# Attention steps regrouped around free units, and rotary embedding of both token tiles in one operation

### What does this kernel compute?

```python
def apply_rope(t, cos, sin):
    t1, t2 = jnp.split(t, 2, axis=-1)
    return jnp.concatenate([t1 * cos - t2 * sin, t2 * cos + t1 * sin], axis=-1)

def sliding_window_attention(h, positions, w_qkv, q_norm, k_norm, sinks, w_o):
    qkv = h @ w_qkv
    q, k, v = jnp.split(qkv, [2048, 2304], axis=-1)
    q, k = rms_norm(q, q_norm), rms_norm(k, k_norm)          # per head of 64
    cos, sin = rope_tables(positions)
    q, k = apply_rope(q, cos, sin), apply_rope(k, cos, sin)
    ...
    scores = einsum(q, k) * 64 ** -0.5                       # blocks of 128 queries, own and previous keys
    scores = where(valid, scores, -inf)
    m = maximum(max(scores), sink)
    p = exp(scores - m)
    probs = p / (sum(p) + exp(sink - m))
    return einsum(probs, v) @ w_o
```

### What was edited?

The attention steps of the first three chunks keep their number but are placed as four, then two units without a step, then two: units 21 to 24, 27, 28 and so on; the last chunk's six stay in a row, in units 45 to 50. The rotation of a query chunk is two calls in place of four: both halves' products with the sine for both token tiles in the unit after the projection's end, and the product with the cosine and the sum in the unit after that. Each operation covers both token tiles. ScalarE's square root for a chunk comes one unit earlier. The key rotation is joined in the same way, in the unit it had.

```diff
 def attend_slot(n):
-    return 21 + 8 * (n // 6) + n % 6
+    c, i = divmod(n, 6)
+    return 21 + 8 * c + i + (2 if c < 3 and i > 3 else 0)
...
-        q_root_at, q_turn = later(Q, 3), later(Q, 4)
+        q_root_at, q_turn = later(Q, 2), later(Q, 4)
...
-        def rotate_swap(src, tmp, n, nh, t):
-            v = src[:, t, :].rearrange("p (h e) -> p h e", e=64)
-            w = tmp[:, t, 0:nh * 64].rearrange("p (h e) -> p h e", e=64)
+        def rotate_swap(src, tmp, n, nh):
+            v = src[:, :, :].rearrange("p t (h e) -> p t h e", e=64)
+            w = tmp[:, :, 0:nh * 64].rearrange("p t (h e) -> p t h e", e=64)
             for h in range(2):
-                b = ropeB[n][:, t, h * 32:h * 32 + 32].unsqueeze(1).to_broadcast([P, nh, 32])
-                e = dve.tensor_tensor(w[:, :, h * 32:h * 32 + 32], v[:, :, 32 - h * 32:64 - h * 32], b, ALU.mult)
+                b = ropeB[n][:, :, h * 32:h * 32 + 32].unsqueeze(2).to_broadcast([P, 2, nh, 32])
+                e = dve.tensor_tensor(w[:, :, :, h * 32:h * 32 + 32], v[:, :, :, 32 - h * 32:64 - h * 32], b, ALU.mult)
             own.mark(e)
...
-        def rotate_sum(src, tmp, n, nh, t):
+        def rotate_sum(src, tmp, n, nh):
...
-            a = ropeA[n][:, t, :].unsqueeze(1).to_broadcast([P, nh, 64])
+            a = ropeA[n][:, :, :].unsqueeze(2).to_broadcast([P, 2, nh, 64])
             own.mark(dve.tensor_tensor(v, v, a, ALU.mult))
             own.wait()
             return dve.tensor_tensor(v, v, w, ALU.add)
...
-            for t in range(2):
-                rotate_swap(kraw, qtmp, "k", 4, t)
-                e = rotate_sum(kraw, qtmp, "k", 4, t)
-            e.then_inc(s.krope, 1)
+            rotate_swap(kraw, qtmp, "k", 4)
+            rotate_sum(kraw, qtmp, "k", 4).then_inc(s.krope, 1)
...
-        def query_rotation(c, piece):
-            t = piece // 2
-            if piece % 2 == 0:
-                rotate_swap(qraw[c % 2], qtmp, "q", 8, t)
-            elif t == 0:
-                own.mark(rotate_sum(qraw[c % 2], qtmp, "q", 8, t))
-            else:
-                rotate_sum(qraw[c % 2], qtmp, "q", 8, t).then_inc(s.qrope, 1)
+        def query_swap(c):
+            rotate_swap(qraw[c % 2], qtmp, "q", 8)
+        def query_sum(c):
+            rotate_sum(qraw[c % 2], qtmp, "q", 8).then_inc(s.qrope, 1)
...
-        q_pieces = [{u + (piece if c else 0): c for u, c in Q.items()} for piece in range(4)]
+        q_swap, q_sum = later(Q, 1), later(Q, 2)
...
-            for piece in range(4):
-                if u in q_pieces[piece]:
-                    query_rotation(q_pieces[piece][u], piece)
+            if u in q_swap:
+                query_swap(q_swap[u])
+            if u in q_sum:
+                query_sum(q_sum[u])
```

### What did one profiled run look like?

The page is one execution under the profiler, slowest core; times in us unless marked ns, Lnnn a source line. Parts: engine busy times, 40 slices in busy tenths (PEclk is TensorE's granted clock), DMA queues, the critical chain, the costliest instruction groups (busy, mean ns, idle before and its releaser), DMA issues.

```text
span 2736.8 us, 34678 instructions
## 1 busy us (share of the span) xinstructions
PE 2707.7 (99%) x13940; PEld 2301.3 (84%) x13940; DVE 1682.3 (61%) x2421; ACT 1366.9 (50%) x2032; POOL 0.2 (0%) x4
## 2 busy tenths in 40 slices
PE   8999999999999999999999999999999999999998
PEld 7778888888888888888888888888888888888886
DVE  6666566556655664565555655544568756785675
ACT  6665544344434455445444644444455535553554
POOL 0000000000000000000000000000000000000000
PEclk9999999999999999999999999999999999999999
DMA  6434666666666677668696565544556566656654
GB/s 227 124 100 155 181 190 187 198 184 192 189 196 190 182 184 199 157 150 181 189 194 220 174 184 187 191 146 157 184 178 207 183 207 178 199 183 202 185 185 146
DMA packets 256994, 495.54 MB, mean 181 GB/s; under 512 B 17201, under 2 KB 18481, under 8 KB 256322
## 3 DMA queue, kind: packets, MB, share of 16 engines
q1 hardware_dynamic: 256834, 493.33, 60.9%
HBM read 491.17 MB, written 2.10 MB: 180 GB/s over the span
## 4 chain that ended last, share of the span: by engine, by line
PE 96%; DVE 2%; ACT 1%; DMA 0%; issue 0%; SPq 0%; ACTq 0%
PE ps L446 29%; PE ps L435 16%; PE ps L437 16%; PE ps L436 16%; PE ps L451 15%; PE ps L425 1%; PE ps L517 1%; PE ps L620 1%; PE ps L681 1%; PE ps L662 1%; ACT sS L952 0%; PE ps L537 0%; DMA raw<-in_attn_w_qkv 0%; PE ps L586 0%; DVE wlo L1280 0%; DVE qraw L1402 0%
## 5 line engine op out<-in xcount | busy, mean ns | idle before, releaser
L862 ACT CAST whi<-raw 128x1024 fp32r<-128x1024 f32 x920 | 967.0, 1052 | 1231.6 <-PE ps L437 633.7
L1280 DVE TENSOR_TENSOR wlo<-raw,whi 128x1024 fp32r<-128x1024 f32 x920 | 1121.2, 1221 | 672.9 <-ACT whi L862 671.9
L446 PE MATMUL ps<-XA,whi 128*128 128x512 f32 x1792 | 449.2, 393 | 0.0
L446 PE MATMUL ps<-XC,whi 128*128 128x512 f32 x1664 | 416.9, 393 | 0.0
L435 PE MATMUL ps<-whi,XB 128*128 128x512 f32 x960 | 377.3, 393 | 0.0
L437 PE MATMUL ps<-whi,XB 128*128 128x512 f32 x960 | 374.1, 390 | 0.0
L436 PE MATMUL ps<-wlo,XB 128*128 128x512 f32 x960 | 374.0, 390 | 0.0
L446 PEld LDWEIGHTS ps<-XA,whi 128*128 128x128 f32 x1792 | 322.8, 189 | 57.7
L446 PEld LDWEIGHTS ps<-XC,whi 128*128 128x128 f32 x1664 | 299.7, 189 | 53.5
L435 PE MATMUL ps<-whi,XA 128*128 128x512 f32 x736 | 293.7, 399 | 3.5 <-DVE wlo L1280 3.5
L437 PE MATMUL ps<-whi,XA 128*128 128x512 f32 x736 | 288.0, 391 | 0.0
(11 more groups left out here) (227 smaller groups left out, 1892.0 us busy)
## 6 DMA issues: line engine op xcount, KB each, us to landing
raw<-in_w_up SPq DMA_DIRECT2D x176, 512.0 KB, 3.8
raw<-in_w_in SPq DMA_DIRECT2D x128, 512.0 KB, 4.8
raw<-in_ffn_w_gate SPq DMA_DIRECT2D x88, 512.0 KB, 4.1
raw<-in_ffn_w_up SPq DMA_DIRECT2D x88, 512.0 KB, 4.1
raw<-in_ffn_w_down SPq DMA_DIRECT2D x88, 512.0 KB, 4.3
raw<-in_w_down SPq DMA_DIRECT2D x88, 512.0 KB, 4.2
raw<-in_w_ckv SPq DMA_DIRECT2D x64, 512.0 KB, 3.9
raw<-in_attn_w_qkv SPq DMA_DIRECT2D x40, 512.0 KB, 3.9
```

Source lines behind the costliest of these rows:

```text
L446: pe.matmul(ps[:, b, :], whi[:, i, j, c], both, start=w.begin and j == 0, stop=False)
L862: act.copy(whi[:, u % NSPL, :, :], raw[:, u % NRAW, :, :]).then_inc(s.hi, 1)
L1280: dve.tensor_tensor(wlo[:, u % NSPL, :, :], raw[:, u % NRAW, :, :], whi[:, u % NSPL, :, :].bitcast(F), ALU.subtract).then_inc(s.lo, 1)
```

### What were the times without the change?

| | |
|---|---|
| median of 3 runs | 2736.11 us (2734.66 to 2736.24) |
| the profiled execution, its own time | 2738.12 us |
| span of its profile | 2736.8 us |
| TensorE (PE) busy | 2707.7 us, 99% |
| VectorE (DVE) busy | 1682.3 us, 61% |
| ScalarE (ACT) busy | 1366.9 us, 50% |
| granted TensorE clock, mean | 0.997 |
| DMA moved | 495.54 MB, mean 181 GB/s |

### What was expected?

TensorE was taken to bound the kernel, so only idle time and slow stretches could be won: 9.6 us of waits, perhaps half a microsecond staying, plus 3 us of clock, sum 12 us, giving 2724 us, between 2718 and 2732 us.

### What happened to the run time?

Faster: a run takes 0.52% less time than it did.

The changed kernel takes 2722.79 us (median of 6 runs, 2722.61 to 2723.36) against 2736.27 us for the kernel before, 13.5 us less; the ratio is 0.9948, 95% interval 0.9938 to 0.9959. The span of its profile is 2721.3 us, the mean granted clock 0.998.

The account below looks back on a forecast made before the run.

Parts of the forecast that it names:

- The waits go, 9.6 us: TensorE's waits for rotated queries (5.8 us), a value's low half (1.5) and a weight half (2.3) go; perhaps half a microsecond stays.
- Moved into units without an attention step, and ended a unit earlier: Later chunks' rotation leaves attention units 24 to 27 for step-free 25 and 26, ending before TensorE asks in unit 28.
- VectorE's work hardly shrinks, and off the path: In the rotation, two VectorE operations of 0.69 us become one of perhaps 1.2 us, which is off the path.
- The clock gives back 3 us: Behind the waits the granted clock sinks to 0.68, 0.65, 0.57; full clock returns 4.4 us, of which 3 us counted.
- New seams may keep VectorE behind, 2740 us: Rival: longer runs of attention steps keep VectorE behind; 7.3 us of waits return, some 4 us is added, giving 2740 us.
- The first chunk: At 64 to 72 us, cutting its rotation in two with weight splits between removes the 2.3 us wait for a weight half.

### Why was the prediction right, and where its reason was too broad?

The forecast was 2724 us, 12 us less, as the sum of 9.6 us of TensorE's idle time and 3 us of clock, less half a microsecond that stays. Measured are 2722.8 us, 13.5 us less.

**The main cause.** Per chunk of queries, VectorE's rotation used to end too late in VectorE's stream: for the three later chunks behind further attention steps, so that TensorE waited 1.94 us for it at each seam (where it goes on to the next chunk) and 0.5 us for a value's low half shortly before; for the first chunk four pieces stood in one block in front of the weight splits, so that TensorE waited 2.3 us for a split. With the rotation alone changed (moved to the two units behind the projection's end, both token tiles in one operation) and the attention steps left where they were, the kernel took 2725.1 us, 11.6 us less than before. That is the bulk of the 13.5 us. Joining the tiles has a small part in it: by estimate 0.4 us of the 1.8 us that went at each seam, as VectorE's rotation of a chunk shrank from 4.0 to 3.6 us; no run parts the two there.

**"The waits go, 9.6 us": right, and all but in full.** 5.8 + 1.5 + 2.3 us of waits were counted, half a microsecond was allowed to stay, and 0.1 us did: for the first chunk's rotation, which ends at 68.83 us, a weight load waits 0.51 us, of which TensorE's idle time shows 0.09 us. Otherwise TensorE waits only for the first load of the input.

**"Moved into units without an attention step, and ended a unit earlier": of these two, the second carries it.** The forecast named both without parting them, so its time was right while its reason was broader than what acts. With the steps regrouped alone and the rotation in its old pieces, the waits at the seams were 7.9 us (7.3 before) and the time 2738.6 us, not faster, although VectorE then had idle time in front of the rotation's last piece. With the rotation alone changed they fell to 1.9 us. The free units take off the remaining 0.6 us at each seam, some 2 us in all. In the kernel before, VectorE was full at the first seam, from 98 us to the rotation's end at 110.9 us, but part of what it did could wait, and the piece that TensorE needed next stood behind it.

**"VectorE's work hardly shrinks, and off the path": right.** Two operations of 0.69 us became one of 1.22 us, as guessed; taking the joining back in the changed kernel cost 0.4 us (2723.2 us), a 0.6 us wait in the first chunk. So it is off the path at the seams, but not quite at the first chunk. What an operation costs beside its elements is, by these durations, 2 x 0.687 - 1.218 = 0.156 us. The Trainium skill, "VectorE: DVE Perf Modes", section on the TRN2 errata, gives (N + 151)/0.96 ns for an fp32 addition of two tensors, by estimate 691 ns for 512 and 1224 ns for 1024 elements; the sums here took 692 and 1224 ns, so the trace agrees.

**"The clock gives back 3 us": right in kind, a little small, and near in part by luck.** The forecast read 4.4 us of lost clock from one stretch of 4 us behind each of three gaps, and counted 3 us because some dips might stay. None stayed. Two of the dips also reach into the stretch beside (granted clock 0.89 in 72 to 76 us and 0.92 in 148 to 152 us); each of the three costs 1.72 us, together 5.2 us; but not every execution has three, and two cost 3.4 us. So the 3 us came near for another reason than the one given. The kernel before ran in groups of times: of 19 executions timed together, ten took 2735.99 to 2736.67 us and nine 2737.67 to 2738.11 us, about 1.6 us apart. Its profiled execution (2738.12 us, of the upper group) has three dips of the clock behind four gaps. One of them, by the microsecond (granted clock third from the end of each line; TensorE is busy throughout):

```profile
151.00:152.00 1.00, 1.00 (x9) 1.00 (x8) 0.00 (x0) 0.00 (x0) 0.00 (x0) 0.69 0.89 338
152.00:153.00 1.00, 1.00 (x8) 0.67 (x8) 0.00 (x0) 0.38 (x1) 0.00 (x0) 0.50 0.19 72
153.00:154.00 1.00, 1.00 (x7) 0.67 (x6) 0.01 (x1) 0.51 (x3) 0.00 (x0) 0.50 0.07 16
154.00:155.00 1.00, 1.00 (x4) 0.77 (x4) 1.00 (x2) 1.00 (x3) 0.00 (x0) 0.60 0.00 0
155.00:156.00 1.00, 1.00 (x6) 0.82 (x5) 0.93 (x4) 0.88 (x1) 0.00 (x0) 1.00 0.00 0
```

After 1.94 us of idle time, from 148.6 to 150.5 us, the clock falls to its half level (0.50, that is 1.2 of 2.4 GHz) for a while, although TensorE works again; the loss is 0.31 + 0.50 + 0.50 + 0.40 = 1.71 us. With a single 2.3 us gap put back into the changed kernel, two executions took about 2724.9 us and two 2726.7 us, and the profile of one of the latter shows one dip of 1.72 us behind that gap. So a gap costs its own length, and in some executions 1.7 us more. Between the two profiled executions (2738.12 and 2722.63 us, 15.5 us apart) this gives 9.6 + 5.2 us, and 0.5 us more lies at the start, where the second weight's work began later in the first of them; 0.2 us stays unassigned. If the lower group of before has two dips (it was not itself profiled), the sum there is 9.6 + 2 x 1.7 = 13.0 us of the 13.4 us between 2736.2 and 2722.8; 0.4 us stays unassigned. The Trainium skill, "TensorE: Matmul & The Clock Gate", Part 1, lists two states of this gate, full clock and half; the rows with 0.50 and 1.00 agree, and those between can be stretches that hold both.

**"New seams may keep VectorE behind, 2740 us": it did not happen.** The eight steps in a row at the end, and the steps of units 27 and 28, which now run on into the next four (the forecast said six), left no wait at all. A time like that was met in another way: with only the steps regrouped it was 2738.6 us, because the rotation's last piece then stood behind the fifth step.

**The first chunk.** The forecast held that cutting its rotation in two, with weight splits between, would do. It does, but not every cut: cut in four like the others, its last piece stood in the unit right before the one in which TensorE asks for it, behind a weight split, and a wait of 1.63 us for the rotation took the place of the 2.3 us for the split (2735.4 us, against 2736.7 us for the kernel before). In two units, with nothing else changed, the wait in its place was 0.6 us (2735.2 us, against 2737.8 us beside it). Neither of these two differences in time is clear of the spread; the waits are what shows them.

### What carries over to other kernels?

In a stream of one engine that serves several consumers, look for the piece that the bounding engine waits for next and see what stands between its operations; moving its end forward (and joining its operations, a small part) brought 11.6 of 13.5 us here, while clearing the units around it without moving that end brought nothing. Before spreading a block of work to let other work through, work out when its last piece is wanted: at the first chunk two pieces fitted but for 0.1 to 0.6 us of wait, four did not (1.63 us). Count an idle gap of TensorE at its own length and, as a chance, at the slow stretch behind it, which in the executions that had it nearly doubled the cost of a gap of 2 us.

### What did the runs show of the hardware?

Gaps of 1.9 to 2.3 us were followed, in some executions and not in others, by a dip of the granted clock to half, which cost 1.7 us; and the times of one kernel fall into groups 1.6 to 1.8 us apart (about 2732.8, 2734.4 and 2736.0 us for the one with only the first chunk in two units), and a median moves by that step when the groups' shares change: the same kernel before had a median of 2736.67 us in one comparison and 2737.76 us in another. The kernels without such gaps stay within 0.4 to 0.8 us (2722.61 to 2723.36 us, 2723.11 to 2723.51 us), and three gaps of 0.65 us left no dip in the one profiled execution of the kernel that had them, whose four times lie close together (2724.95 to 2725.25 us). The length of a gap does not settle it: the gap of 1.9 to 2.0 us at the first seam was followed by no dip in any of the four profiled executions that had it, and one of 1.63 us by none in one, while the like gap at the third seam was followed by a dip in all four. That each group has one dip more than the one below it is read from its times and from the profiles of single executions; which of the gaps bring a dip, and why only in some executions, stays open.
